# Token groups of 512, 320 and 256 in the feed-forward parts of a hybrid decoder step, and a later place for the last split of h

## The chip, the core and the metric

The kernel runs on one core of a Trainium2 chip, as one program: TensorE (PE, with its weight loads as PEld), VectorE (DVE), ScalarE (ACT), GpSimd (POOL) and SyncE (SP, which issues most of the DMAs). The metric is the device time of one execution in microseconds.

## The reference

One inference step of one decoder layer, for 1024 prompt tokens and 64 sample tokens (8 sequences of 8), width 1024, in float32. The token axis is 1088 long.

```
x = x + 0.5 * swiglu_ffn(x, ffn1_norm, ffn1_w_gate, ffn1_w_up, ffn1_w_down)   # D_FF = 2816
mix = token_mixer(rmsnorm(x, mix_norm))       # RG-LRU heads and gated linear attention
x = x + mix
x = x + cross_attend(x, mem_k, mem_v, xattn_norm, w_cq, w_co)                 # 256 memory tokens
x = x + 0.5 * swiglu_ffn(x, ffn2_norm, ffn2_w_gate, ffn2_w_up, ffn2_w_down)
y = rmsnorm(x, final_norm)

def swiglu_ffn(x, g, w_gate, w_up, w_down):
    h = rmsnorm(x, g)
    return (silu(h @ w_gate) * (h @ w_up)) @ w_down
```

The change touches the two feed-forward parts (ffn1 and ffn2) and the norms that begin and follow them.

## The kernel before

Everything is kept transposed: features on the 128 partitions, tokens along the free axis. `x` stays on the chip as 8 tiles of 128 features by 1088 tokens.

Every large product is made of three matmuls, so that float32 accuracy comes out of a faster format: each operand is split into a rounded half (hi) and a rest (lo), and `split_mm` (L1734) issues hi x hi, hi x lo and lo x hi into the same PSUM bank (L1736 to L1738). The weights are split as they arrive: a DMA brings the raw tile, ScalarE copies it to the hi half (L772), GpSimd subtracts to get the lo half (L696).

A feed-forward part runs over 22 tiles of 128 hidden features, two tiles in a pass, 11 passes (`ITS`). The tokens are cut into three groups (`OFFS`, `NS`: 384, 384 and 320 tokens). A pass on TensorE (`body` in the tensor block, L1798) is:

- six gate and up steps s = 0 to 5, one for each hidden tile and group; each is two accumulations of 8 x 3 matmuls, into one bank for gate and one for up, of four banks in turns. In the first pass the steps go group by group (`ffn_step`), in the others hidden tile by hidden tile, so s = 5 is the second tile's last group;
- the downs: for each group 8 output tiles of 2 x 3 matmuls, in a ring of four PSUM banks. Before a tile is begun, the addition that reads the bank four tiles ago must be done (L1842).

ScalarE applies silu to the gate bank (`step`, L843). VectorE multiplies by the up bank into `hf` (L1296), rounds `hf` to `h_hi` (the cast, L1300), subtracts to get `h_lo` (L1302), and after the six steps adds half of every down tile into `x` (L1310). Each engine takes its instructions in the order in which they are written. The DMAs of the next pass's gate and up weights are issued after step 2 and after step 5, those of the down weights at the pass's end.

During the first feed-forward part's passes the same engines also split the weights of the mixer and of attention and store them in DRAM ("staging"): ScalarE copies (L783), GpSimd subtracts (L701), six tiles a pass in all passes but the last, three behind step 2 and three behind the weights that follow step 5. The second part has no staging.

A norm is made of squares on ScalarE (L810), sums over feature tiles on VectorE (`norm_sum`, L1144 and L1145) or GpSimd (L730 and L732), statistics and spread on TensorE in pieces of 128 tokens (L1763, L1785), a root on ScalarE (L823), a reciprocal (L1137), and rows scaled on VectorE (L1215) that ScalarE rounds (L838) and VectorE subtracts (L1227). In the first pass of a part the norms of groups 1 and 2 go beside the steps of the group before; in the last pass the next norm of group 0 goes beside the downs of groups 1 and 2. The final norm's rows go to `yb` (L1244) and out by DMA.

The wait of the ring that the prediction speaks of, on TensorE:

```
for n in range(3):
    pe.wait_ge(hid_done, ...)
    for m in range(KT):
        if f or not first or KT * n + m >= 4:
            pe.wait_ge(x_added, X + Q * it + KT * n + m - 3)
```

Of the kernel before, what the change touches and what calls it, by code (L numbers as in the profile page):

```python
# [19 lines left out]
P = 128  # L20
# [14 lines left out]
NMAX = 384  # L35
NPROMPT = [384, 384, 256]
# [58 lines left out]
def _norm(kind, n):  # L95
    if kind == "rgo":
        a = Norm(kind, n, 1, 4, NS[n], 1)
    elif kind == "glo":
        a = Norm(kind, n, 4, 1, NS[n], 1)
    elif kind == "mem":  # L100
        a = Norm(kind, n, 1, 8, MEM, 2)
    elif kind == "fin":
        a = Norm(kind, n, 1, 8, NS[n], 1)
    else:
        a = Norm(kind, n, 1, 8, NS[n], 4 if (kind, n) in PAIRED else 2)
# [148 lines left out]
def program(nc, a, out):  # L254
# [4 lines left out]
    with ctx:  # L259
# [11 lines left out]
        sq, o = at("sq", [P, 4, NMAX], o)  # L271
# [15 lines left out]
        sq_c, q = at("sq_c", [P, 4, NMAX], q)  # L287
        sq_d, _ = at("sq_d", [P, 4, NMAX], q)
        a_hi, a_lo = [None] * 3, [None] * 3
        for n in range(3):  # L290
            a_hi[n], o = at(f"a_hi{n}", [P, KT, NS[n]], o, F32R)
            a_lo[n], o = at(f"a_lo{n}", [P, KT, NS[n]], o, F32R)
# [5 lines left out]
        sil, o = at("sil", [P, 2, NMAX], o)  # L298
        sq_b, _ = at("sq_b", [P, 4, NMAX], o - 4 * 2 * NMAX)
        hf, o = at("hf", [P, 2, NMAX], o)  # L300
# [55 lines left out]
        ybuf, o = at("ybuf", [P, 4, NMAX], o)  # L356
        kmem, o2 = at("kmem", [P, KT, MEM], conv_rows)
# [8 lines left out]
        w_al, o = at("w_al", [P, KT, 32], o)  # L366
        w_a2, o = at("w_a2", [P, 2 * P], o)
# [109 lines left out]

        def norm_source(kind, n, q):
# [6 lines left out]
            return (memx if kind == "mem" else x)[:, 4 * q:4 * q + 4, slice(0, N) if kind == "mem" else tokens(n)]  # L485
# [35 lines left out]
        def squares(kind, n, q):  # L521
# [3 lines left out]
            return sq_b if q and (kind == "fin" or (kind, n) in (("ffn1", 0), ("ffn1", 1), ("mix", 0), ("ffn2", 1))) else sq  # L525

        def pair_rows(kind, n, i):
# [3 lines left out]
            return frow[:, 2 * i % 4:2 * i % 4 + 2, TOK - NS[n]:TOK]  # L531

        def pair_halves(kind, n, i):

            hi, lo = (xh[n], xl[n]) if kind == "mix" else (a_hi[n], a_lo[n])
            return hi[:, 2 * i:2 * i + 2, 0:NS[n]], lo[:, 2 * i:2 * i + 2, 0:NS[n]]
# [7 lines left out]
        def _(sp):  # L544
            def load_x_half(h, done):
                sp.dma_start(x[:, 4 * h:4 * h + 4, tokens(0)], a["x"].rearrange("(k p) t -> p k t", p=P)[:, 4 * h:4 * h + 4, tokens(0)])\
                  .then_inc(done, 16)

            def load_x(n):
                sp.dma_start(x[:, :, tokens(n)], a["x"].rearrange("(k p) t -> p k t", p=P)[:, :, tokens(n)]).then_inc(x_in[n], 16)  # L550
# [126 lines left out]
            def store_y(n, rows):  # L677
                sp.dma_start(out["y"].rearrange("(k p) t -> p k t", p=P)[:, rows, tokens(n)], yb[:, rows, tokens(n)]).then_inc(y_stored, 16)
# [81 lines left out]
        def _(act):  # L760
# [79 lines left out]
            def ffn(f):  # L840
                kinds = (("ffn1", "mix"), ("ffn2", "fin"))[f]

                def step(q0, s, first):  # L843
                    _, n = ffn_step(first, s)
                    act.wait_ge(gu_done, f * GATE_UP_STEPS + q0 + s + 1)
                    if f or not first or s >= 2:
                        act.wait_ge(h_done, f * GATE_UP_STEPS + q0 + s - 1)
                    N = NS[n]
                    nc.scalar.activation(sil[:, s % 2, 0:N], ps[:, 4 + 2 * (s % 2), 0:N], ACT.Silu).then_inc(silu_done, 1)  # L849
# [267 lines left out]
        def _(dve):  # L1117
# [37 lines left out]
            def norm_rows(kind, n, between=None):  # L1155
# [5 lines left out]
                for half in range(p.groups * p.rows // 4):  # L1161
                    for r in range(4):
# [5 lines left out]
                        dst = yb[:, row, tokens(n)] if kind == "fin" else rowbuf[:, r, :]  # L1168
# [37 lines left out]
            def pair_scale(kind, n, i):  # L1206
# [6 lines left out]
                for r in range(2):  # L1213
                    c = GAINS[kind] + 2 * i + r
                    ins = nc.vector.scalar_tensor_tensor(out=pair_rows(kind, n, i)[:, r, :], in0=x[:, 2 * i + r, tokens(n)],  # L1215
# [21 lines left out]
            def fin_rows(n, lo, hi):  # L1237

                p = NORMS["fin", n]
                for row in range(lo, hi):  # L1240
# [3 lines left out]
                    ins = nc.vector.scalar_tensor_tensor(out=yb[:, row, tokens(n)], in0=x[:, row, tokens(n)], scalar=vec[:, c:c + 1],  # L1244
# [26 lines left out]
            def ffn(f):  # L1271
# [3 lines left out]
                def body(it, first, last=False):  # L1275
                    q0 = 6 * it
                    for s in range(6):
                        ft, n = ffn_step(first, s)
                        N = NS[n]
# [16 lines left out]
                        nc.vector.tensor_tensor(hf[:, s % 2, 0:N], sil[:, s % 2, 0:N], ps[:, b + 1, 0:N], ALU.mult).then_inc(h_done, 1)  # L1296
                        if f or not first:
                            dve.wait_ge(down_done, X + Q * it - Q + KT * (n + 1))
                        dve.wait_ge(h_done, G + q0 + s + 1)
                        nc.vector.tensor_copy(h_hi[ft][:, tokens(n)], hf[:, s % 2, 0:N]).then_inc(hhi_done, 1)  # L1300
                        dve.wait_ge(hhi_done, G + q0 + s + 1)
                        nc.vector.tensor_tensor(h_lo[ft][:, tokens(n)], hf[:, s % 2, 0:N], h_hi[ft][:, tokens(n)].bitcast(F32), ALU.subtract)\  # L1302
                          .then_inc(hid_done, 1)
                    for n in range(3):
                        def add(m):
                            d = X + Q * it + KT * n + m
                            dve.wait_ge(down_done, d + 1)
                            if f or not first:
                                dve.wait_ge(x_added, d - Q + 1)
                            nc.vector.scalar_tensor_tensor(out=x[:, m, tokens(n)], in0=ps[:, m % 4, 0:NS[n]], scalar=0.5,  # L1310
                                                           in1=x[:, m, tokens(n)], op0=ALU.mult, op1=ALU.add).then_inc(x_added, 1)
# [372 lines left out]
            for n in range(3):  # L1684
# [48 lines left out]
        def _(pe):  # L1733
# [59 lines left out]
            def ffn(f):  # L1793
# [4 lines left out]
                def body(it, first, last=False):  # L1798
                    for s in range(6):
# [10 lines left out]
                        for u in range(2):  # L1810
                            w = 2 * ft + u
                            for k in range(KT):
# [5 lines left out]
                                ins = split_mm(ps[:, 4 + 2 * (s % 2) + u, 0:NS[n]], w_hi_sb[:, w, c], w_lo_sb[:, w, c],  # L1818
# [9 lines left out]
                    for n in range(3):  # L1828
                        pe.wait_ge(hid_done, G + 6 * it + (2 * n + 2 if first else 3 + n + 1))
                        for m in range(KT):  # L1830
# [13 lines left out]
                            for ft in range(2):  # L1844
                                ins = split_mm(ps[:, m % 4, 0:NS[n]], w_hi_sb[:, 4 + ft, c], w_lo_sb[:, 4 + ft, c],
                                               h_hi[ft][:, tokens(n)], h_lo[ft][:, tokens(n)], ft == 0, ft == 1)
# [534 lines left out]
```

## Time and profile before

| | |
|---|---|
| device time, three runs | 2379.21 us median (2378.66 to 2383.64) |
| span of the profiled execution, first to last instruction | 2379.0 us |
| TensorE busy | 2343.7 us, 99% |
| TensorE weight loads busy | 2285.3 us, 96% |
| VectorE busy | 1062.5 us, 45% |
| ScalarE busy | 494.6 us, 21% |
| GpSimd busy | 519.1 us, 22% |
| mean granted clock of TensorE | 0.995 of full speed |
| moved by DMA | 352.50 MB, mean 148 GB/s |

The profiled execution's own time is not recorded apart from its span, which is 0.2 us under the median of the runs. A busy share says that an engine had an instruction in it. Matmuls are pipelined, so that the distance between the starts of two matmuls, not the duration shown, is what one costs.

### The profile page before, as it was taken

What the parts mean: (1) busy time and instruction counts of PE and PEld (TensorE: products, weight loads), DVE (VectorE), ACT (ScalarE), POOL (GpSimd) and SP (SyncE); (2) the same over time, 40 slices, a digit from 0 to 9 for tenths busy, and PEclk for the clock granted to TensorE, in tenths of its full rate; (3) what the DMA queues carried; (4) which work ended last, traced back from release to release, by engine and by line L of the source; (5) the groups of instructions that cost most, each with busy time, mean ns of one, the idle gap of its engine ahead of it and who ended that gap; (6) DMA issues with size and microseconds to landing.
All of it is one profiled execution on the core that took longest, in us unless ns stands there. A gap on an engine that the chain in (4) does not pass through costs nothing. (4 is left out here: it accounts for less than half of the span.)

```text
span 2379.0 us, 36652 instructions
## 1 busy us (share of the span) xinstructions
PE 2343.7 (99%) x14996; PEld 2285.3 (96%) x14996; DVE 1062.5 (45%) x1696; ACT 494.6 (21%) x697; POOL 519.1 (22%) x239
## 2 busy tenths in 40 slices
PE   7999999999999999999999999999999999999998
PEld 7999999999999989899889999799999999999998
DVE  6434334444334574565642423444443344443345
ACT  4222212122211241321410221331111011111101
POOL 2444334344432000000001000022221222221121
PEclk9999999999999999999999999999999999999999
DMA  4554454454452465666678376731101010111112
GB/s 158 213 212 168 159 194 175 151 212 168 159 194 89 156 214 182 212 222 240 231 261 316 145 254 252 276 110 54 53 36 53 35 53 35 53 35 53 35 36 76
DMA packets 89475, 352.50 MB, mean 148 GB/s; under 512 B 8944, under 2 KB 16432, under 8 KB 79152
## 3 DMA queue, kind: packets, MB, share of 16 engines
q1 hardware_dynamic: 89104, 351.12, 40.3%
q8 instruction: 64, 1.05, 0.2%
q10 hardware_dynamic: 288, 0.18, 0.0%
q14 instruction: 19, 0.16, 0.0%
HBM read 280.54 MB, written 70.72 MB: 148 GB/s over the span
## 5 line engine op out<-in xcount | busy, mean ns | idle before, releaser
L1736 PE MATMUL ps<-a_hi,w_sb 128*128 128x384 f32 (+1 forms) x2112 | 691.6, 327 | 6.6 <-DVE a_lo L1227 4.6
L1738 PE MATMUL ps<-a_hi,w_sb 128*128 128x384 f32 (+1 forms) x2112 | 689.9, 327 | 0.0
L1737 PE MATMUL ps<-a_lo,w_sb 128*128 128x384 f32 (+1 forms) x2112 | 689.7, 327 | 0.0
L696 POOL TENSOR_TENSOR w_sb<-w_raw,w_sb 128x1024 fp32r<-128x1024 f32 x132 | 317.7, 2415 | 1066.4 <-ACT w_sb L772 1066.4
L1736 PEld LDWEIGHTS ps<-a_hi,w_sb 128*128 128x128 f32 x2112 | 397.7, 188 | 8.3 <-issue 3.5
L1737 PEld LDWEIGHTS ps<-a_lo,w_sb 128*128 128x128 f32 x2112 | 397.8, 188 | 0.0
L1738 PEld LDWEIGHTS ps<-a_hi,w_sb 128*128 128x128 f32 x2112 | 397.6, 188 | 0.0
L1310 DVE SCALAR_TENSOR_TENSOR x<-ps,x 128x384 f32<-128x384 f32 (+1 forms) x528 | 279.2, 534 | 199.7 <-PE ps L1738 199.7
L1296 DVE TENSOR_TENSOR hf<-sil,ps 128x384 f32<-128x384 f32 x132 | 70.1, 531 | 646.9 <-ACT sil L849 646.9
L1736 PE MATMUL ps<-h_hi,w_sb 128*128 128x384 f32 (+1 forms) x1056 | 344.7, 326 | 0.0
L1738 PE MATMUL ps<-h_hi,w_sb 128*128 128x384 f32 (+1 forms) x1056 | 344.2, 326 | 0.0
L1737 PE MATMUL ps<-h_lo,w_sb 128*128 128x384 f32 (+1 forms) x1056 | 344.1, 326 | 0.0
L849 ACT ACTIVATE sil<-ps 128x384 f32<-128x384 f32 x132 | 62.4, 473 | 1125.8 <-PE ps L1738 1125.7
L1302 DVE TENSOR_TENSOR h_lo<-hf,h_hi 128x384 fp32r<-128x384 f32 x132 | 239.5, 1815 | 4.6
L1736 PEld LDWEIGHTS ps<-h_hi,w_sb 128*128 128x128 f32 x1056 | 198.3, 188 | 0.3 <-DVE x L1310 0.3
L1737 PEld LDWEIGHTS ps<-h_lo,w_sb 128*128 128x128 f32 x1056 | 198.2, 188 | 0.0
L1738 PEld LDWEIGHTS ps<-h_hi,w_sb 128*128 128x128 f32 x1056 | 198.2, 188 | 0.0
L730 POOL TENSOR_TENSOR sq<-sq 128x768 f32<-128x768 f32 (+2 forms) x18 | 31.8, 1769 | 691.9 <-ACT sq L810 691.9
L772 ACT ACTIVATE w_sb<-w_raw 128x1024 fp32r<-128x1024 f32 x132 | 139.1, 1056 | 101.8 <-DMA w_raw<-in_ffn_gate 92.7
L701 POOL TENSOR_TENSOR st_w<-st_raw,st_w 128x1024 fp32r<-128x1024 f32 x60 | 145.2, 2448 | 48.8 <-ACT st_w L783 48.8
L1736 PE MATMUL ps<-mo_hi,w_sb 128*128 128x384 f32 (+1 forms) x384 | 125.7, 327 | 0.7 <-DVE mo_lo L1676 0.7
L1738 PE MATMUL ps<-mo_hi,w_sb 128*128 128x384 f32 (+1 forms) x384 | 125.1, 326 | 0.0
(262 smaller groups left out, 2717.2 us busy)
## 6 DMA issues: line engine op xcount, KB each, us to landing
w_sb<-split SPq DMA_DIRECT2D x148, 1024.0 KB, 5.2
split<-st_w SPq DMA_DIRECT2D x60, 1024.0 KB, 4.1
st_raw<-in_mix_tiles SPq DMA_DIRECT2D x60, 512.0 KB, 5.9
w_raw<-in_ffn_gate SPq DMA_DIRECT2D x44, 512.0 KB, 3.6
w_raw<-in_ffn_up SPq DMA_DIRECT2D x44, 512.0 KB, 4.4
w_raw<-in_ffn_down SPq DMA_DIRECT2D x44, 512.0 KB, 4.3
kc<-in_cache_k SPq DMA_DIRECT2D x5, 1024.0 KB, 8.5
kc<-in_cache_v SPq DMA_DIRECT2D x4, 1024.0 KB, 9.6
```

What stands on the lines that cost most here:

```text
L696: nc.gpsimd.tensor_tensor(w_lo_sb[:, slot_, :], raw[:, slot_, :], w_hi_sb[:, slot_, :].bitcast(F32), ALU.subtract)\
L701: nc.gpsimd.tensor_tensor(st_w[:, j % 3, 1, :], st_raw[:, j % 3, 1, :], st_w[:, j % 3, 0, :].bitcast(F32), ALU.subtract)\
L730: nc.gpsimd.tensor_tensor(buf[:, 0:2, 0:p.N], buf[:, 0:2, 0:p.N], buf[:, 2:4, 0:p.N], ALU.add).then_inc(pool_half, 1)
L772: nc.scalar.activation(w_hi_sb[:, slot_, :], raw[:, slot_, :], ACT.Copy).then_inc(w_hi, 1)
L849: nc.scalar.activation(sil[:, s % 2, 0:N], ps[:, 4 + 2 * (s % 2), 0:N], ACT.Silu).then_inc(silu_done, 1)
L1296: nc.vector.tensor_tensor(hf[:, s % 2, 0:N], sil[:, s % 2, 0:N], ps[:, b + 1, 0:N], ALU.mult).then_inc(h_done, 1)
L1302: nc.vector.tensor_tensor(h_lo[ft][:, tokens(n)], hf[:, s % 2, 0:N], h_hi[ft][:, tokens(n)].bitcast(F32), ALU.subtract)\
L1310: nc.vector.scalar_tensor_tensor(out=x[:, m, tokens(n)], in0=ps[:, m % 4, 0:NS[n]], scalar=0.5, in1=x[:, m, tokens(n)], op0=ALU.mult, op1= ...
L1736: nc.tensor.matmul(dst, w_h, x_h, start=start, stop=False)
L1737: nc.tensor.matmul(dst, w_h, x_l, start=False, stop=False)
L1738: return nc.tensor.matmul(dst, w_l, x_h, start=False, stop=stop)
```

## The change

The feed-forward parts and the final norm get groups of their own, 512, 320 and 256 tokens (`FOFFS`, `FNS`, `ftokens`); the mixer and attention keep 384, 384 and 320. All three products are still made for every group. Buffers are laid out anew: `sil` is one buffer of 512 instead of two of 384, so that ScalarE's silu waits for the multiplication of the step before; the second half of the squares of the first group has a buffer of its own (`sq_e`). The loads of `x` and the stores of `y` are cut at the new groups. Of ffn2's norms, those of groups 0 and 1 now wait for the attention output of one more token group, and VectorE sums group 1's first squares behind tile 6 instead of tile 4. On VectorE the cast and the subtraction of step 5 are issued behind the additions of group 0 and ahead of those of group 1. The core of the diff (the same edit in many places stands once):

```
+FOFFS = [0, 512, 832]
+FNS = [512, 320, 256]
+FMAX = 512
...
-        sq, o = at("sq", [P, 4, NMAX], o)
+        sq, o = at("sq", [P, 4, FMAX], o)
...
-        sil, o = at("sil", [P, 2, NMAX], o)
-        hf, o = at("hf", [P, 2, NMAX], o)
+        sil, o = at("sil", [P, FMAX], o)
+        hf, o = at("hf", [P, 2, FMAX], o)
...
+        def ftokens(n):
+            return slice(FOFFS[n], FOFFS[n] + FNS[n])
...
-                eng.wait_ge(evicted, FIRST["co", n] + 8)
+                eng.wait_ge(evicted, FIRST["co", min(n + 1, 2)] + (4 if n == 1 else 8))
...
+            if q and (kind, n) in (("ffn1", 0), ("fin", 0)):
+                return sq_e
...
+                    elif (kind, n) == ("ffn2", 1):
+                        act.wait_ge(evicted, FIRST["co", 2] + 8)
...
-                    if f or not first or s >= 2:
-                        act.wait_ge(h_done, f * GATE_UP_STEPS + q0 + s - 1)
+                    if f or not first or s >= 1:
+                        act.wait_ge(h_done, f * GATE_UP_STEPS + q0 + s)
...
+                    def hidden(s, ft, n):
+                        if f or not first:
+                            dve.wait_ge(down_done, X + Q * it - Q + KT * (n + 1))
+                        dve.wait_ge(h_done, G + q0 + s + 1)
+                        nc.vector.tensor_copy(h_hi[ft][:, ftokens(n)], hf[:, s % 2, 0:FNS[n]]).then_inc(hhi_done, 1)
+                        dve.wait_ge(hhi_done, G + q0 + s + 1)
+                        nc.vector.tensor_tensor(h_lo[ft][:, ftokens(n)], hf[:, s % 2, 0:FNS[n]], h_hi[ft][:, ftokens(n)].bitcast(F32), ALU.subtract)\
+                          .then_inc(hid_done, 1)
...
-                        nc.vector.tensor_tensor(hf[:, s % 2, 0:N], sil[:, s % 2, 0:N], ps[:, b + 1, 0:N], ALU.mult).then_inc(h_done, 1)
...
+                        nc.vector.tensor_tensor(hf[:, s % 2, 0:N], sil[:, 0:N], ps[:, b + 1, 0:N], ALU.mult).then_inc(h_done, 1)
+                        if s < 5:
+                            hidden(s, ft, n)
                     for n in range(3):
+                        if n == 1:
+                            hidden(5, 1, 2)
+
                         def add(m):
...
-                    if n == 2 and j == 4:
+                    if n == 2 and j == 6:
                         norm_sum("ffn2", 1, 0)
...
-                                ins = split_mm(ps[:, 4 + 2 * (s % 2) + u, 0:NS[n]], w_hi_sb[:, w, c], w_lo_sb[:, w, c],
+                                b = 4 + 2 * (s % 2) + u
+                                ins = split_mm(ps[:, b, 0:FNS[n]], w_hi_sb[:, w, c], w_lo_sb[:, w, c],
                                                a_hi[n][:, k, :], a_lo[n][:, k, :], k == 0, k == KT - 1)
```

## Rows read from the trace of the kernel before

**Rows 1.** Busy time of each engine in one repeated pass: busy us (instructions), granted clock, DMA.

```profile
499.75:570.85 71.10, 71.10 (x435) 71.10 (x434) 29.87 (x42) 14.44 (x18) 28.85 (x12) 1.00 0.47 177
```

**Rows 2.** Timeline of TensorE, second part: start us, us, engine, line, operation.

```profile
1909.95 0.34 PE L1736 MATMUL ps<-h_hi,w_sb 128*128 128x384 f32 x1
...
1926.62 0.31 PE L1736 MATMUL ps<-h_hi,w_sb 128*128 128x320 f32 x1
```

**Rows 3.** Timeline of TensorE, memory keys (256 columns) and memory values (512).

```profile
1188.96 0.29 PE L1736 MATMUL ps<-xm_hi,w_sb 128*128 128x256 f32 x1
...
1191.35 0.28 PE L1738 MATMUL ps<-xm_hi,w_sb 128*128 128x256 f32 x1
...
1234.09 0.39 PE L1902 MATMUL ps<-w_sb,xm_hi 128*128 128x512 f32 x1
...
1236.81 0.39 PE L1902 MATMUL ps<-w_sb,xm_hi 128*128 128x512 f32 x1
```

**Rows 4.** Timeline of GpSimd, two repeated passes of the first part.

```profile
486.11 2.39 POOL L696 TENSOR_TENSOR w_sb<-w_raw,w_sb 128x1024 fp32r<-128x1024 f32 x1 [0.97 <-ACT w_sb L772]
...
509.32 7.11 POOL L701 TENSOR_TENSOR st_w<-st_raw,st_w 128x1024 fp32r<-128x1024 f32 x3
...
580.24 7.12 POOL L701 TENSOR_TENSOR st_w<-st_raw,st_w 128x1024 fp32r<-128x1024 f32 x3
```

**Rows 5.** Timeline of VectorE in the first of these passes.

```profile
486.17 2.74 DVE L1302 TENSOR_TENSOR h_lo<-hf,h_hi 128x384 fp32r<-128x384 f32 x1
...
508.29 0.56 DVE L1310 SCALAR_TENSOR_TENSOR x<-ps,x 128x384 f32<-128x384 f32 x1 [0.39 <-PE ps L1738]
```

**Rows 6.** Timelines of VectorE and of GpSimd in the first pass.

```profile
24.39 0.95 DVE L1144 TENSOR_TENSOR sq_b<-sq_b 128x768 f32<-128x768 f32 x1
25.37 2.64 DVE L1145 TENSOR_TENSOR sq_b<-sq_b 128x384 f32<-128x384 f32 x1
...
65.98 0.75 DVE L1300 CAST h_hi<-hf 128x384 fp32r<-128x384 f32 x1
...
24.43 5.83 POOL L696 TENSOR_TENSOR w_sb<-w_raw,w_sb 128x1024 fp32r<-128x1024 f32 x2 [8.89 <-ACT w_sb L772]
...
61.73 7.27 POOL L701 TENSOR_TENSOR st_w<-st_raw,st_w 128x1024 fp32r<-128x1024 f32 x3 [7.60 <-ACT st_w L783]
```

**Rows 7.** Timelines of ScalarE, VectorE and TensorE at the start.

```profile
5.71 1.48 ACT L810 ACTIVATE sq<-x 128x1536 f32<-128x1536 f32 x1 [2.42 <-DMA x<-in_x]
7.96 1.48 ACT L810 ACTIVATE sq_b<-x 128x1536 f32<-128x1536 f32 x1 [0.76 <-DMA x<-in_x]
9.35 2.23 ACT L772 ACTIVATE w_sb<-w_raw 128x1024 fp32r<-128x1024 f32 x2
...
9.47 0.96 DVE L1144 TENSOR_TENSOR sq_b<-sq_b 128x768 f32<-128x768 f32 x1 [0.69 <-ACT sq_b L810]
10.46 0.56 DVE L1145 TENSOR_TENSOR sq_b<-sq_b 128x384 f32<-128x384 f32 x1
...
21.06 1.95 DVE L1227 TENSOR_TENSOR a_lo<-frow,a_hi 128x768 fp32r<-128x768 f32 x2
...
18.07 0.66 PE L1736 MATMUL ps<-a_hi,w_sb 128*128 128x384 f32 x1 [3.28 <-DVE a_lo L1227]
```

**Rows 8.** Start of the second part: timelines of GpSimd and TensorE, then one window.

```profile
1575.13 5.00 POOL L696 TENSOR_TENSOR w_sb<-w_raw,w_sb 128x1024 fp32r<-128x1024 f32 x2 [8.14 <-ACT w_sb L772]
...
1577.98 0.83 PE L1763 MATMUL ps<-cst,sq_b 128*128 128x1 f32 x6 [1.10 <-DVE sq_b L1145]
...
1580.00:1584.00 4.00, 3.82 (x12) 3.82 (x13) 1.47 (x3) 2.06 (x3) 0.13 (x1) 0.50 0.01 2
```

**Rows 9.** Timeline of VectorE at the end.

```profile
2356.46 0.61 DVE L1244 SCALAR_TENSOR_TENSOR yb<-x,vec,ps 128x384 f32<-128x384 f32 x1 [1.03 <-PE ps L1785]
...
2363.45 0.48 DVE L1310 SCALAR_TENSOR_TENSOR x<-ps,x 128x320 f32<-128x320 f32 x1
2369.19 5.83 DVE L1244 SCALAR_TENSOR_TENSOR yb<-x,vec,ps 128x384 f32<-128x384 f32 x12
```

More of the change, by code:

```diff
@@ L102, in _norm @@
     elif kind == "fin":
-        a = Norm(kind, n, 1, 8, NS[n], 1)
+        a = Norm(kind, n, 1, 8, FNS[n], 1)
     else:
-        a = Norm(kind, n, 1, 8, NS[n], 4 if (kind, n) in PAIRED else 2)
+        a = Norm(kind, n, 1, 8, (FNS if kind in ("ffn1", "ffn2") else NS)[n], 4 if (kind, n) in PAIRED else 2)
     a.index = len(NORMS)
@@ L286, in program @@
         yb, q = at("yb", [P, KT, TOK], operands)
-        sq_c, q = at("sq_c", [P, 4, NMAX], q)
-        sq_d, _ = at("sq_d", [P, 4, NMAX], q)
+        sq_c, q = at("sq_c", [P, 4, FNS[2]], q)
+        sq_d, q = at("sq_d", [P, 4, FNS[2]], q)
+        sq_e, sq_e_end = at("sq_e", [P, 4, FNS[0]], q)
         a_hi, a_lo = [None] * 3, [None] * 3
-        for n in range(3):
-            a_hi[n], o = at(f"a_hi{n}", [P, KT, NS[n]], o, F32R)
-            a_lo[n], o = at(f"a_lo{n}", [P, KT, NS[n]], o, F32R)
+        a_hi[0], o = at("a_hi0", [P, KT, FNS[0]], o, F32R)
+        a_both, o = at("a_both", [P, 2, KT, FNS[2]], o, F32R)
+        a_hi[2], a_lo[2] = a_both[:, 0], a_both[:, 1]
+        a_hi[1], o = at("a_hi1", [P, KT, FNS[1]], o, F32R)
+        assert q >= o
+        a_lo[1], o = at("a_lo1", [P, KT, FNS[1]], o, F32R)
+        assert sq_e_end <= o
+        a_lo[0], o = at("a_lo0", [P, KT, FNS[0]], o, F32R)
         h_hi, h_lo = [None] * 2, [None] * 2
@@ L476, in tokens, with group @@
             return slice(OFFS[n], OFFS[n] + NS[n])
+        def ftokens(n):
+            return slice(FOFFS[n], FOFFS[n] + FNS[n])
+        def group(kind, n):
+            return ftokens(n) if kind in ("ffn1", "ffn2", "fin") else tokens(n)
         def norm_source(kind, n, q):
@@ L484, in norm_source @@
                 return osb[:, :, 0:N]
-            return (memx if kind == "mem" else x)[:, 4 * q:4 * q + 4, slice(0, N) if kind == "mem" else tokens(n)]
+            return (memx if kind == "mem" else x)[:, 4 * q:4 * q + 4, slice(0, N) if kind == "mem" else group(kind, n)]
         GATE_UP_STEPS = 6 * ITS
@@ L524, in squares @@
                 return (sq_c, sq_d)[q]
-            return sq_b if q and (kind == "fin" or (kind, n) in (("ffn1", 0), ("ffn1", 1), ("mix", 0), ("ffn2", 1))) else sq
+            if q and (kind, n) in (("ffn1", 0), ("fin", 0)):
+                return sq_e
+            return sq_b if q and (kind == "fin" or (kind, n) in (("ffn1", 1), ("mix", 0), ("ffn2", 1))) else sq
         def pair_rows(kind, n, i):
@@ L530, in pair_rows @@
                 return sq[:, 2 * i % 4:2 * i % 4 + 2, 0:NS[n]]
[L531 removed]
+            return frow[:, 2 * i % 4:2 * i % 4 + 2, TOK - FNS[n]:TOK]
         def pair_halves(kind, n, i):
[L535 to L536 removed]
+            hi, lo, N = (xh[n], xl[n], NS[n]) if kind == "mix" else (a_hi[n], a_lo[n], FNS[n])
+            return hi[:, 2 * i:2 * i + 2, 0:N], lo[:, 2 * i:2 * i + 2, 0:N]
         def rows_apart(kind, n):
@@ L677, in store_y @@
             def store_y(n, rows):
-                sp.dma_start(out["y"].rearrange("(k p) t -> p k t", p=P)[:, rows, tokens(n)], yb[:, rows, tokens(n)]).then_inc(y_stored, 16)
+                sp.dma_start(out["y"].rearrange("(k p) t -> p k t", p=P)[:, rows, ftokens(n)], yb[:, rows, ftokens(n)]).then_inc(y_stored, 16)
             for n in range(3):
@@ L1167, in norm_rows @@
                         c = gain + (0 if kind == "glo" else row)
-                        dst = yb[:, row, tokens(n)] if kind == "fin" else rowbuf[:, r, :]
+                        dst = yb[:, row, ftokens(n)] if kind == "fin" else rowbuf[:, r, :]
                         ins = nc.vector.scalar_tensor_tensor(out=dst, in0=norm_source(kind, n, half)[:, r, :],
@@ L1214, in pair_scale @@
                     c = GAINS[kind] + 2 * i + r
-                    ins = nc.vector.scalar_tensor_tensor(out=pair_rows(kind, n, i)[:, r, :], in0=x[:, 2 * i + r, tokens(n)],
+                    ins = nc.vector.scalar_tensor_tensor(out=pair_rows(kind, n, i)[:, r, :], in0=x[:, 2 * i + r, group(kind, n)],
                                                          scalar=vec[:, c:c + 1], in1=bank("rb", kind, n, 0)[:, 0:p.N],
@@ L1243, in fin_rows @@
                     c = GAINS["fin"] + row
-                    ins = nc.vector.scalar_tensor_tensor(out=yb[:, row, tokens(n)], in0=x[:, row, tokens(n)], scalar=vec[:, c:c + 1],
+                    ins = nc.vector.scalar_tensor_tensor(out=yb[:, row, ftokens(n)], in0=x[:, row, ftokens(n)], scalar=vec[:, c:c + 1],
                                                          in1=bank("rb", "fin", n, 0)[:, 0:p.N], op0=ALU.mult, op1=ALU.mult)
```

32 lines of the change are left out of this document (13 added, 19 removed).

## The prediction

> **What bounds it now.** I read the windows of one repeated pass of the feed-forward loop first. A pass lasts 71.10 us and TensorE is busy for all of it, at full granted clock [rows 1]. The timeline of TensorE then gives the price of a matmul as the distance between starts, since the shown ends are modelled. In the downs, 96 matmuls of 384 columns lie between 1909.95 and 1926.62, 173.6 ns each [rows 2]. The memory stage has the same product at 256 columns, 20 steps from 1188.96 to 1191.35, 119.5 ns, and at 512, 12 steps from 1234.09 to 1236.81, 226.7 ns [rows 3]. The three lie on one line, 0.418 ns a column plus about 13 ns, so 320 columns cost 146.6. A pass is 144 matmuls at each of the three widths: 144 x (173.6 + 173.6 + 146.6) = 71.1 us, the pass as measured. So the repeated passes stream and wait for nothing. What TensorE loses lies at the edges: the start, the two first passes, the two last passes and the end.
>
> **The change, part by part.** I make the sum against the profiled span of 2379.0 us; the median of the runs is 2379.2.
>
> The widths. A pass after is 144 x (226.7 + 146.6 + 119.5) = 71.0 us. Count and columns are the same and the price is a line, so this term is 0. What moves is where the columns stand: group 0 takes 10.88 us per step or per eight downs instead of 8.32, group 1 takes 7.04 instead of 8.32, group 2 takes 5.76 instead of 7.04.
>
> The moved split (repeated passes). Before, the cast and the subtraction of the last step stand before the additions, when GpSimd is idle. After, they stand behind the eighth addition of group 0. In the pass shown the downs begin at 499.74 (the eighth addition starts at 508.29, and it starts 8.55 us into the downs [rows 5]). With 2.56 us more in group 0 it starts at 11.1 us into the downs and lasts about 0.6 before the next can start. The cast comes at 11.7. In the second part GpSimd is done by then, since it has only two weight splits there. In the first part it runs three splits for the staging right behind: 509.32 for 7.11 us, 9.6 to 16.7 us into the downs, each 2.37 us [rows 4]; the other repeated passes have it within 0.4 us of that, as at 580.24, which is 9.4 into its downs. So the cast falls into the first of three.
>
> What happens then is in the rows. A subtraction asked for beside a GpSimd split lasts 2.74 us, until 0.41 us after the split's end: 486.17 against 486.11 for 2.39 [rows 4, 5]. A cast that was asked for inside a run of three lasted 0.75 and slipped in between two of them (65.98 against 61.73) [rows 6]. And when GpSimd is the one that waits, it is next: its split, asked for at 24.43 behind a sum of 24.39, made the next sum last 2.64 instead of 0.56 [rows 6]. So the waiting side takes the port. In the case here the cast slips in at the end of the first split (about 12.1, until 12.4), the second split takes the port, the subtraction waits for it until 14.7 and ends near 15.0, and the first addition of group 1 ends near 15.45. Queued behind the subtraction are all additions of group 1, and TensorE waits for the first of them: the fifth tile of group 1 uses its bank again, at 10.88 + 4 x 0.88 = 14.4. It stands 1.05 us, and the additions (0.45 each against 0.88 a tile) catch up at once. The nine repeated passes have the staging behind their last step: 9 x 1.05 = +9.5 us. Bounds: 0 if the subtraction is also let through, 3.4 each (30 us) if the cast has to wait for the second split and the subtraction for the third.
>
> The Trainium skill ("SBUF — State Buffer", Who interferes with whom) states that VectorE and GpSimd share one pair of SBUF ports under an exclusive lock that the loser waits out for a whole instruction, and that an instruction of VectorE with two SBUF inputs, or a cast, takes part while one with a single SBUF input does not. The rows above agree, with 2.74 us for a subtraction and 0.56 for an addition out of PSUM beside the same run; without such a lock this term would be 0 and the sum 2386.5.
>
> The start. The halves of x are 1024 KB instead of 768. Their squares wait for the DMA at 5.71 and 7.96, 786 kB in 2.25 us [rows 7], so the second lands 1.4 us later. On the way to the first matmul (18.07, behind a subtraction) the squares cost 0.4 more, the two sums 0.4, statistics and spread with four pieces instead of three 0.85, four scaled rows and a subtraction 0.8: +3.9. The pairs then come each 2.66 us instead of 2.04 (the fourth is ready at 23.0, the end of 21.06 + 1.95 [rows 7]), which adds 1.3 by the fourth, and the 30 matmuls behind it 1.6: +6.8 at the end of the first step. Of this 2.56 comes back as narrower groups and 0.4 is a wait for GpSimd that falls away: +3.85. Then the port. The sum of 768 columns is asked for at 9.47 and the weight copy, which frees GpSimd's split, at 9.35 [rows 7]; the second sum (0.56 us) started at 10.46, just when GpSimd did. With 1024 columns the first sum lasts 1.22, GpSimd asks inside it, and by rows 6 it goes next: the second sum loses 2.15. I take +6.0, bounds 3.85 and 6.5.
>
> The first passes. The last group's rows are shorter, but the cover is too: steps 2 and 3 are 7.04 instead of 8.32. In the first part the fifth step after is 1.3 us shorter and its successor waits for an h that stands behind three staging copies on ScalarE: +1.0 (0 to 3, by whether a split catches the subtraction there). In the second part, without those copies, 0 (-0.3 to +1).
>
> The last pass of the first part. Between the end of group 0 and the mixer's spread lie groups 1 and 2's first tile, 7.76 us instead of 9.20, while group 0 is 2.56 longer: the spread is 1.1 later. The first statistics are asked for at 14.4 and the sum is ready at 14.85: +0.45, and 0.2 at the spread. VectorE's eight narrower additions return 0.5: +1.3 (0.5 to 2).
>
> The start of the second part. TensorE waits for statistics at 1577.98 and for GpSimd's two splits (1575.13 for 5.00 us) and then runs at half clock, 0.50 granted between 1580 and 1584 [rows 8]. All of that hangs on the statistics in the middle of the first step. Half a step is now 5.44 instead of 4.16 us, and the squares are 0.2 shorter: the 2.75 us of waiting become 1.35. If so short a wait leaves the clock at 2.4 GHz, 12 matmuls at 320 ns instead of 174 and six small ones are saved too, 2.6. I take -4.0, bounds -4.4 and -1.4. ffn2's second group is squared later, behind more evictions, but 14 us ahead of its use: 0.
>
> The end. The final norm's first squares wait for the moved split (12.6 into the downs), last 1.9, and its sum 1.95: 16.5, where TensorE asks at 14.4: +2.05. With 1.1 for the shorter cover and 0.85 for wider statistics and spread the first row starts 4.0 later. Eight rows and eight additions alternate from 2356.46 to the last addition at 2363.45 [rows 9], 0.93 a pair; 512 and 256 columns make it 1.055: +1.0. Behind them, squares, a sum, and the rows (5.83 us for twelve [rows 9]) of narrower groups return 1.8. Sum +3.2 (2 to 4).
>
> Together 0 + 9.5 + 6.0 + 1.0 + 1.3 - 4.0 + 0 + 3.2 = +17.0, so 2396.
>
> **Rivals.** A: VectorE gets the port at every hand-over (as the cast of 65.98 did). Then neither the passes (-9.5), nor the start (-2.15), nor the first pass (-1.0) pays, and the time is 2383, within 0.2% of before and so not slower. It decides where the subtraction ends before about 14.0 into the downs. The sum at 25.37 speaks against it. B: GpSimd's next split is ahead of the cast as well: 3.4 us each, 9 x 2.35 more, 2417. The cast of 65.98 speaks against. The same section of the Trainium skill says that issue order decides; by that rule a split that stands ready in GpSimd's queue before the cast would go first, which is B. C: matmuls of 512 columns are dearer in the loop than in the memory stage. There are 144 x 22 = 3168 of them; 4 ns each would give 2409. Nothing in rows 3 asks for it. D: they are cheaper by over 7 ns, which would make the kernel faster than 2374; rows 3 show no such step.
>
> **Chances.** Forecast 56%, A 20%, B 11%, C 7%, D 3%, and 3% for a gain at the edges that I do not see. The likeliest case alone, with the bounds of its edge terms, spans 2390 to 2403. To leave out no more than two in ten, the range goes from 2382 to 2414, which takes in A and C and comes near B. 0.2% is 4.8 us, about what a measurement of this kernel tells from no change. A lies mostly inside it: same 18%, slower 77%, faster 5%.
>
> **What would show it.** Right: in the first part, in nine passes, a subtraction of h of 256 columns that lasts over 2 us in the middle of the downs, and a TensorE wait for x of about 1 us a pass, none in the second part; passes of 72.1 and 71.0 us; a first matmul near 24; no half clock near 1583. Wrong: passes of 71.0 in the first part (A), of 74 (B), or longer ones in the second part as well (C).

## The result and the profile after

The changed kernel takes 2401.22 us (median of 4 runs, 2397.05 to 2404.91) against 2380.04 us in the same comparison: ratio 1.008, 95% interval [1.0062, 1.0097]. It is 21 us slower; 17 had been forecast. The profiled execution took 2402.86 us, its span is 2401.0, 22.0 above the span before.

Where the 22.0 us lie is read by dividing both spans at the same matmuls of TensorE's timeline: the first one, the first of the downs in a pass, the mixer's first and the second part's first. All columns are us of profiled executions.

| kernel | first matmul | to first downs | nine passes | last downs to mixer | mixer | second part to its downs | last downs to end |
|---|---|---|---|---|---|---|---|
| before | 18.07 | 55.09 | 639.90 | 27.06 | 756.38 | 57.97 | 42.50 |
| changed | 23.95 | 55.14 | 650.03 | 28.60 | 756.62 | 55.95 | 48.59 |

The first pass of downs (71.1) and the ten passes of the second part (711.00) are the same in both and left out. The differences, in the order of the columns, are +5.9, +0.1, +10.1, +1.5, +0.2, -2.0 and +6.1.

The windows of the changed kernel, one repeated pass of each part, with the columns of [rows 1] (length, busy us of PE, PEld, DVE, ACT and POOL, granted clock, DMA share, GB/s):

```profile
439.09:511.23 72.14, 71.37 (x435) 65.43 (x434) 27.54 (x42) 14.44 (x18) 29.86 (x12) 1.00 0.46 174
1712.49:1783.59 71.10, 71.10 (x434) 65.42 (x433) 27.60 (x42) 8.76 (x12) 14.97 (x6) 1.00 0.13 44
```

The second part streams as before, with its widest matmuls; the first part loses a microsecond a pass. Timelines of GpSimd, VectorE and TensorE in the first of these two passes, whose downs begin at 439.09, answer to [rows 4, 5]:

```profile
444.15 4.78 POOL L715 TENSOR_TENSOR w_sb<-w_raw,w_sb 128x1024 fp32r<-128x1024 f32 x2 [6.44 <-ACT w_sb L791]
448.88 7.37 POOL L720 TENSOR_TENSOR st_w<-st_raw,st_w 128x1024 fp32r<-128x1024 f32 x3
...
450.20 0.69 DVE L1341 SCALAR_TENSOR_TENSOR x<-ps,x 128x512 f32<-128x512 f32 x1 [0.58 <-PE ps L1769]
450.81 0.63 DVE L1305 CAST h_hi<-hf 128x256 fp32r<-128x256 f32 x1
451.47 2.52 DVE L1307 TENSOR_TENSOR h_lo<-hf,h_hi 128x256 fp32r<-128x256 f32 x1
453.91 2.29 DVE L1341 SCALAR_TENSOR_TENSOR x<-ps,x 128x320 f32<-128x320 f32 x5
...
453.37 0.31 PE L1769 MATMUL ps<-h_hi,w_sb 128*128 128x320 f32 x1
454.45 0.41 PE L1767 MATMUL ps<-h_hi,w_sb 128*128 128x320 f32 x1 [0.77 <-DVE x L1341]
```

GpSimd's run of three splits begins 9.8 us into the downs. The cast, asked for at 11.7, takes 0.63, the subtraction behind it 2.52 until 14.9, and only then comes the first addition of group 1, for which TensorE stands 1.08 - 0.15 = 0.93 us. The matmul behind the wait takes 0.25 us to the next start (454.45 to 454.70) instead of 0.15. Together these are the 72.14 - 71.10 of the window. The other eight repeated passes show the same: the subtraction takes 2.51 or 2.52 us in all nine, and TensorE stands between 0.93 and 1.11 us.

The start, answering to [rows 7]: the second sum stands beside GpSimd's first weight split.

```profile
12.57 2.71 DVE L1167 TENSOR_TENSOR sq_e<-sq_e 128x512 f32<-128x512 f32 x1
...
12.30 5.19 POOL L715 TENSOR_TENSOR w_sb<-w_raw,w_sb 128x1024 fp32r<-128x1024 f32 x2 [11.85 <-ACT w_sb L791]
...
23.95 0.77 PE L1767 MATMUL ps<-a_hi,w_sb 128*128 128x512 f32 x1 [4.04 <-DVE a_lo L1249]
```

The start of the second part and the end, answering to [rows 8, 9]: TensorE's timeline at its two waits, the windows behind them (columns as above), and the first row of the final norm.

```profile
1599.17 0.50 PE L1767 MATMUL ps<-a_hi,w_sb 128*128 128x512 f32 x1 [1.29 <-POOL w_sb L715]
...
2369.01 0.69 PE L1794 MATMUL ps<-cst,sq 128*128 128x1 f32 x5 [2.03 <-DVE sq L1167]
...
1600.00:1604.00 4.00, 4.00 (x14) 3.14 (x14) 1.81 (x3) 1.03 (x2) 0.00 (x0) 0.60 0.01 2
...
2372.00:2378.00 6.00, 6.00 (x27) 6.00 (x26) 1.88 (x5) 0.44 (x2) 0.00 (x0) 0.50 0.00 0
...
2379.30 0.75 DVE L1266 SCALAR_TENSOR_TENSOR yb<-x,vec,ps 128x512 f32<-128x512 f32 x1 [1.43 <-PE ps L1816]
```

Two things differ from the forecast here: the clock still falls at 1600, and it falls again, to 1.2 GHz, in the last downs from 2371 to 2378. The kernel before ran at 2.4 GHz in its last downs:

```profile
2356.00:2362.00 6.00, 6.00 (x45) 6.00 (x45) 5.54 (x12) 3.53 (x3) 4.90 (x4) 1.00 0.20 73
```

### The profile page after: what moved, and what is told of

It is laid out like the page before. It is cut to its first block and busy times, and to the rows that moved or that the text cites. A ratio compares the mean times of both kernels' runs of the same rounds, so it can differ in the third digit from the quotient of the medians.

```text
span 2401.0 us, 36654 instructions
## 1 busy us (share of the span) xinstructions
PE 2350.4 (98%) x14996; PEld 2163.5 (90%) x14996; DVE 1018.9 (42%) x1696; ACT 493.6 (21%) x697; POOL 535.2 (22%) x239
## 3 DMA queue, kind: packets, MB, share of 16 engines
q8 instruction: 64, 1.05, 0.2%
## 5 line engine op out<-in xcount | busy, mean ns | idle before, releaser
L1767 PE MATMUL ps<-a_hi,w_sb 128*128 128x320 f32 (+1 forms) x1408 | 494.9, 351 | 6.1 <-DVE a_lo L1249 4.0
L1768 PE MATMUL ps<-a_lo,w_sb 128*128 128x320 f32 (+1 forms) x1408 | 493.4, 350 | 0.0
L1769 PE MATMUL ps<-a_hi,w_sb 128*128 128x320 f32 (+1 forms) x1408 | 493.1, 350 | 0.0
L1329 DVE TENSOR_TENSOR hf<-sil,ps 128x512 f32<-128x512 f32 (+1 forms) x132 | 70.3, 533 | 705.1 <-ACT sil L871 705.1
L1341 DVE SCALAR_TENSOR_TENSOR x<-ps,x 128x512 f32<-128x512 f32 (+2 forms) x528 | 279.4, 534 | 202.3 <-PE ps L1769 200.2
L1767 PE MATMUL ps<-h_hi,w_sb 128*128 128x512 f32 (+2 forms) x1056 | 348.2, 330 | 8.4 <-DVE x L1341 8.4
L1768 PE MATMUL ps<-h_lo,w_sb 128*128 128x512 f32 (+2 forms) x1056 | 346.5, 328 | 0.0
L1769 PE MATMUL ps<-h_hi,w_sb 128*128 128x512 f32 (+2 forms) x1056 | 346.3, 328 | 0.0
L1767 PEld LDWEIGHTS ps<-a_hi,w_sb 128*128 128x128 f32 x1408 | 265.5, 189 | 35.3 <-issue 4.3
L1769 PEld LDWEIGHTS ps<-a_hi,w_sb 128*128 128x128 f32 x1408 | 265.2, 188 | 28.3
L1768 PEld LDWEIGHTS ps<-a_lo,w_sb 128*128 128x128 f32 x1408 | 265.7, 189 | 27.6
L1767 PE MATMUL ps<-a_both,w_sb 128*128 128x256 f32 x704 | 199.8, 284 | 2.2 <-DVE a_both L1249 1.6
L1768 PE MATMUL ps<-a_both,w_sb 128*128 128x256 f32 x704 | 199.2, 283 | 0.0
L1769 PE MATMUL ps<-a_both,w_sb 128*128 128x256 f32 x704 | 199.2, 283 | 0.0
L1307 DVE TENSOR_TENSOR h_lo<-hf,h_hi 128x512 fp32r<-128x512 f32 (+1 forms) x132 | 193.4, 1465 | 4.5
```

Of the source, the lines that this page charges most:

```text
L1307: nc.vector.tensor_tensor(h_lo[ft][:, ftokens(n)], hf[:, s % 2, 0:FNS[n]], h_hi[ft][:, ftokens(n)].bitcast(F32), ALU.subtract)\
L1329: nc.vector.tensor_tensor(hf[:, s % 2, 0:N], sil[:, 0:N], ps[:, b + 1, 0:N], ALU.mult).then_inc(h_done, 1)
L1341: nc.vector.scalar_tensor_tensor(out=x[:, m, ftokens(n)], in0=ps[:, m % 4, 0:FNS[n]], scalar=0.5, in1=x[:, m, ftokens(n)], op0=ALU.mult, o ...
L1767: nc.tensor.matmul(dst, w_h, x_h, start=start, stop=False)
L1768: nc.tensor.matmul(dst, w_h, x_l, start=False, stop=False)
L1769: return nc.tensor.matmul(dst, w_l, x_h, start=False, stop=stop)
```

## The experiments

The theory: the passes lose their time because the moved subtraction and GpSimd's run of three staging splits want the same port, so that the order on VectorE and the neighbour on GpSimd both matter and the sizes do not. The rivals: the sizes, or the place behind the additions by itself. Each was timed beside the kernel before on the same chip; medians are given with the ratio to it and its 95% interval.

**e1, the split ahead again.** The order undone, the sizes kept.

```diff
-                        if s < 5:
-                            hidden(s, ft, n)
+                        hidden(s, ft, n)
...
-                        if n == 1:
-                            hidden(5, 1, 2)
```

> The changed kernel with its group sizes, but the last step's split of h stands ahead of the first group's additions again. If the loss of the repeated passes is the subtraction behind GpSimd's staging run, the nine passes of the first part fall from 72.23 us to 71.10 (-10.2) and no subtraction of 256 columns lasts over 1 us there; at the end the final norm's squares start 0.7 earlier, so TensorE's 2.2 us of waiting shrink to about 1.5 (-1 to -4, by whether the clock still falls): 2388, between 2385 and 2391. Rival: the sizes do it (tiles of 320 columns leave the additions too little room whatever stands ahead of them): passes stay at 72.2 and the time near 2400.

2387.24 us, 1.0026 [1.0016, 1.0035]. The nine passes take 639.90. The window of one of them:

```profile
436.96:508.06 71.10, 71.10 (x434) 65.42 (x433) 25.47 (x42) 14.45 (x18) 29.64 (x12) 1.00 0.47 177
```

So the sizes cost nothing in the passes, and the rival falls. The end takes 44.96 us here; e3 below, with the later squares and the same clock, 45.69.

**e2, the move alone**, in the kernel before with 384, 384 and 320.

```diff
+                    def hidden(s, ft, n):
...
-                        nc.vector.tensor_copy(h_hi[ft][:, tokens(n)], hf[:, s % 2, 0:N]).then_inc(hhi_done, 1)
...
+                        if s < 5:
+                            hidden(s, ft, n)
                     for n in range(3):
+                        if n == 1:
+                            hidden(5, 1, 2)
```

> The kernel before with its groups of 384, 384 and 320 and only the last step's split of h moved behind the first group's additions. Port theory: the cast is asked for about 9.1 us into the downs, beside a weight split that ends at 9.8; the subtraction is then behind the first staging split (until 12.2) and ends near 12.6; TensorE wants the first addition of group 1 at 12.5 and gets it near 13.1: 0.65 us in each of nine passes of the first part, none in the second; the end about 0.7 later. Together +6.5: 2386, ratio 1.0027. Rival (the loss belongs to the new sizes): no change, 2380.

2389.68 us, 1.0032 [1.002, 1.0044]. Nine passes take 647.66, +0.86 each where 0.65 was expected; the second part's 711.00. VectorE and GpSimd in the pass whose downs begin at 288.79:

```profile
297.81 1.15 DVE L1283 CAST h_hi<-hf 128x320 fp32r<-128x320 f32 x1
298.99 2.56 DVE L1285 TENSOR_TENSOR h_lo<-hf,h_hi 128x320 fp32r<-128x320 f32 x1
301.47 1.47 DVE L1319 SCALAR_TENSOR_TENSOR x<-ps,x 128x384 f32<-128x384 f32 x3
...
294.00 4.78 POOL L696 TENSOR_TENSOR w_sb<-w_raw,w_sb 128x1024 fp32r<-128x1024 f32 x2 [8.12 <-ACT w_sb L772]
298.74 5.06 POOL L701 TENSOR_TENSOR st_w<-st_raw,st_w 128x1024 fp32r<-128x1024 f32 x2
```

The cast waits for the end of a weight split (1.15), the subtraction for the whole of the staging split behind it. It ends at 301.55, 12.76 into the downs, 0.2 later than expected. So the move costs the passes their time with the old sizes too. The total is 3.7 over the expected 2386. Of the profiled span, 10.2 longer than before, 7.8 are the nine passes and 1.1 the end (43.63); 1.6 are the mixer (757.95), which the edit leaves alone.

**e3, the staging later.** Now VectorE's order is the changed one, and GpSimd waits.

```diff
                     if f == 0:
+                        pool.wait_ge(hid_done, 6 * it + 6)
                         for j in range(3, 6):
                             stage_low(it, j)
```

> The changed kernel, with GpSimd's three staging splits behind the downs' start made to wait until the last split of h is done. Port theory: the subtraction of 256 columns lasts 0.43 us again, nine passes of 71.1, 10.2 us less: 2391 (2388 to 2394), although the split of h still stands behind the additions. Rival (the place of the split in VectorE's order costs the time, with or without GpSimd): 2401. A new loss would be staging that comes too late for the next pass, seen as passes over 71.1 with TensorE waiting for weights.

2389.14 us, 1.0035 [1.0022, 1.0048]; nine passes 639.90. The same place in VectorE's order, without a neighbour:

```profile
303.70 0.28 DVE L1306 CAST h_hi<-hf 128x256 fp32r<-128x256 f32 x1
304.02 0.42 DVE L1308 TENSOR_TENSOR h_lo<-hf,h_hi 128x256 fp32r<-128x256 f32 x1
304.37 1.06 DVE L1342 SCALAR_TENSOR_TENSOR x<-ps,x 128x320 f32<-128x320 f32 x2
...
304.61 7.16 POOL L720 TENSOR_TENSOR st_w<-st_raw,st_w 128x1024 fp32r<-128x1024 f32 x3 [2.84 <-DVE h_lo L1308]
```

0.42 us in place of 2.52. The additions stand just as late in the order as in the changed kernel, and nothing is lost. It takes both, the place and the neighbour.

**e4, the second sum first**, at the start.

```diff
                 before = f * FFN_TILES
+                if f == 0:
+                    pool.wait_ge(summed, 2)
                 for k in range(4):
```

> The changed kernel, with GpSimd's first weight split made to wait until the second sum of the first norm is done. Port theory: the second sum lasts 0.69 us instead of 2.71, the statistics and the first matmul come 2.0 us earlier (near 21.95 instead of 23.95), and GpSimd's two splits, 0.9 later, are still done by 18.5: 2399, 2 us under the changed kernel. Rival (another wait sets the start, such as the row pairs or the weights): the first matmul moves by less than 0.5 and the time stays at 2401.

2399.65 us, 1.0076 [1.0063, 1.0089]. The difference to the changed kernel is too small for the medians; the trace shows it. Second sum, GpSimd's splits and first matmul:

```profile
12.38 0.69 DVE L1169 TENSOR_TENSOR sq_e<-sq_e 128x512 f32<-128x512 f32 x1
...
13.15 4.65 POOL L715 TENSOR_TENSOR w_sb<-w_raw,w_sb 128x1024 fp32r<-128x1024 f32 x2 [12.70 <-DVE sq_e L1169]
...
21.74 0.77 PE L1769 MATMUL ps<-a_hi,w_sb 128*128 128x512 f32 x1 [4.04 <-DVE a_lo L1251]
```

2.0 us of the sum go, and the first matmul comes 2.2 earlier. What is left, 21.74 against 18.07 [rows 7], is +3.7, near the +3.85 that the prediction worked out for the wider group itself; its parts were not measured one by one.

**e5, the final statistics later.** Additions of group 1 go ahead of the final norm's sums, and TensorE asks later. The excerpt has TensorE's side:

```diff
-                            if last and n == 1 and m == 4:
+                            if last and (n, m) == ((1, 7) if f else (1, 4)):
...
-                            if last and n == 1 and m == 6:
+                            if last and (n, m) == ((2, 4) if f else (1, 6)):
...
-                            if last and n == 2 and m == 1:
+                            if last and (n, m) == ((2, 6) if f else (2, 1)):
```

> The changed kernel, with the final norm's work for group 0 put later in the last pass: three additions of group 1 ahead of the first sum, three more ahead of the second, one between its two halves; TensorE asks for the statistics at tile 7 of group 1 and tile 4 of group 2 and spreads at tile 6 of group 2; the rows come behind six additions. If the 6.2 us that the end costs are TensorE's wait of 2.2 us and the stretch at half clock that follows it, both go, the clock stays at 1.00 until the last down, and the end is 5.5 us shorter: 2395.5. Rival (VectorE's rows and additions set the end, whatever TensorE does): less than 1.5 us are gained, 2400.

2397.88 us, 1.0078 [1.0064, 1.0091]. The wait of 2.03 us is gone, but the end takes 46.15 us, not 43. TensorE's timeline and its clock in the last downs:

```profile
2376.51 0.80 PE L1810 MATMUL ps<-cst,sq 128*128 128x1 f32 x6 [1.74 <-POOL sq L751]
...
2366.00:2372.00 6.00, 6.00 (x52) 6.00 (x50) 5.47 (x12) 1.28 (x1) 0.00 (x0) 1.00 0.00 0
2372.00:2378.00 6.00, 4.26 (x37) 4.10 (x37) 1.79 (x5) 3.53 (x4) 3.96 (x4) 1.00 0.01 3
```

A new wait, for GpSimd's sum of the next norm (1.74 us), took the old one's place. The experiment doesn't tell what the wait is worth. It showed a full clock at the end, but so did two kernels that left the wait as it was, which settles the end better: e3 and e4 have the changed kernel's code there, with waits of 2.04 and 2.03. In e3 the clock stays:

```profile
2357.07 1.02 PE L1795 MATMUL ps<-cst,sq 128*128 128x1 f32 x8 [2.04 <-DVE sq L1168]
...
2354.00:2360.00 6.00, 3.96 (x31) 3.73 (x29) 4.96 (x8) 4.02 (x3) 0.00 (x0) 1.00 0.00 0
2360.00:2366.00 6.00, 6.00 (x48) 5.84 (x48) 3.38 (x8) 2.70 (x3) 1.48 (x1) 1.00 0.00 0
```

Its end takes 45.69 us, that of e4 45.70, that of the changed kernel 48.59. So the change costs 45.7 - 42.5 = 3.2 us at the end, and the fall of the clock 2.9 more in that execution.

**e6, the weight copies first**, at the start of the second part.

```diff
-                            norm_squares("ffn2", 1, (1,))
                         ffn_prep(f, 0, 2)
                         ffn_prep(f, 0, 3)
+                        if f:
+                            norm_squares("ffn2", 1, (1,))
```

> The changed kernel, with ScalarE's copies of the third and fourth weight tile of the second part put ahead of the second squares of group 1. If TensorE's 1.5 us of waiting after the first step are GpSimd's two weight splits (1594.12 for 5.00 us), which wait for these copies, they are done by 1593, the wait goes, and the half clock that follows it (0.50 from 1600 to 1602) goes too: 3.5 us less, 2397.7. Rival (the statistics or an h take the wait's place): under 1 us less, 2401.

2397.72 us, 1.0084 [1.007, 1.0098]. That the median meets the expectation is luck: e10 below, the changed kernel unedited, has a lower one. The trace shows what the edit does. GpSimd's splits of the third and fourth tile now lie early in the first step, which begins at 1582.76:

```profile
1583.07 2.40 POOL L715 TENSOR_TENSOR w_sb<-w_raw,w_sb 128x1024 fp32r<-128x1024 f32 x1 [1.11 <-ACT w_sb L791]
1586.75 2.37 POOL L715 TENSOR_TENSOR w_sb<-w_raw,w_sb 128x1024 fp32r<-128x1024 f32 x1 [1.28 <-ACT w_sb L791]
```

TensorE has no wait there and the clock stays at 1.00. The second part's first downs come after 52.97 us instead of 55.95; e10 parts this into 1.4 for the wait and 1.6 for the clock. At the end, whose code is the changed kernel's, the clock does fall here, behind a wait of 2.04, and the end takes 47.28 us: 1.6 over e3 and e4, where 2.9 were lost in the first profile.

**e10, the changed kernel again**, unedited, to see what its spread is.

> The changed kernel once more, unedited, to see what its spread from 2397 to 2405 is. If the waits are fixed by the program and only the clock's answer to them differs from execution to execution, every stage of the trace without a clock below 1.00 lasts what it lasted before (nine passes 650, end 45.7 without and 48.6 with a stretch at half clock), and the times lie between 2396 and 2405. Rival (the waits themselves differ): the nine passes or the start move by more than 1.5 us.

2396.64 us (2395.92 to 2402.27), 1.0071 [1.0057, 1.0085]. Nine passes 649.46, first matmul 24.14, both within the 1.5 us that the rival needed. The start of the second part has the same wait as the first profile, to the hundredth, and no fall of the clock. The end has its wait, a fall behind it, and takes 48.59 again. Both in turn:

```profile
1600.23 0.50 PE L1767 MATMUL ps<-a_hi,w_sb 128*128 128x512 f32 x1 [1.29 <-POOL w_sb L715]
...
1600.00:1604.00 4.00, 3.77 (x20) 3.24 (x21) 1.91 (x4) 2.09 (x3) 0.18 (x1) 1.00 0.01 2
...
2368.51 1.02 PE L1794 MATMUL ps<-cst,sq 128*128 128x1 f32 x8 [2.04 <-DVE sq L1167]
...
2372.00:2376.00 4.00, 4.00 (x17) 4.00 (x18) 0.76 (x2) 0.26 (x1) 0.00 (x0) 0.50 0.00 0
```

The second part reaches its downs in 54.40 us where the first profile took 55.95. These two waits come with the program; whether the clock falls behind one differs from execution to execution, and with it the time.

**e7, four mends together**: e3, e4, e5 and e6.

> The changed kernel with four mends together: staging behind the split of h, the second sum ahead of GpSimd's first split, the final statistics later, and the weight copies ahead of the squares. If these are separate terms: -10.2 - 2.0 - 5.5 - 3.5 = -21, 2380, the time of the kernel before. If they overlap or one mend disturbs another, more than 2385.

2385.25 us, 1.0025 [1.0015, 1.0034]. Passes 639.90, first matmul 21.86 and second part 52.97 are as in the single runs. The median is 5 us over the expected 2380 and just past the 2385 of the rival: the terms don't add up as put. The largest miss is e5's again: the end takes 46.26 where 48.59 - 5.5 = 43.1 was expected, 3.2 more. The rest of the 5 is not traced: the profiled execution, at 2383.48, is the fastest of the eleven.

**e11, the groups mended**: e1, e4 and e6, with the end as it is.

> The changed kernel's groups of 512, 320 and 256 with the last split of h ahead of the additions, the second sum ahead of GpSimd's first split, and the weight copies ahead of the squares: what the groups cost by themselves. Against the kernel before with the same copies (2376.3): start +3.8, first pass -0.3, last pass of the first part +1.5, start of the second part +0.3, end +2.5, streaming 0; together +7.8, less 1.2 for what lies in other waits: 2382 to 2384. Rival (the wide groups gain in streaming once the waits are gone): under 2376.

2386.04 us, 1.0022 [1.0013, 1.0031], above the expectation by 2. Its profile has the end with a falling clock (47.85; e1, with the same code there, 44.96). Without that, 2385.1 - 2.9 = 2382.2 us of span remain. Against e8 below: first matmul 21.91 to 17.94, last downs to mixer 28.61 to 27.06, second part to its downs 52.94 to 52.71, and the end, 44.96 without the fall to 42.50. These are +4.0, +1.5, +0.2 and +2.5, near the terms expected, with both at 71.10 in the repeated passes. The wide groups gain nothing in streaming that could pay for this.

**e8, the kernel before with the weight copies first**: the edit of e6, in the kernel before.

> The kernel before, with ScalarE's copies of the third and fourth weight tile of the second part ahead of the second squares of group 1. The splits on GpSimd then end before the squares, the second sum (2.73 us beside them) lasts 0.56, TensorE's 2.75 us of waiting at 1577.98 and the half clock behind it (about 2.6) go: 2374.6, ratio 0.9977. Rival (the time comes back at the next norm or at the end): 2380.

2376.34 us, 0.9985 [0.9976, 0.9994]: a little faster than both kernels. VectorE's second sum and the window in which the clock had been 0.50 [rows 8]:

```profile
1577.17 0.56 DVE L1146 TENSOR_TENSOR sq_b<-sq_b 128x384 f32<-128x384 f32 x1
...
1580.00:1584.00 4.00, 4.00 (x27) 4.00 (x26) 2.32 (x5) 2.66 (x3) 0.00 (x0) 1.00 0.01 2
```

The second part reaches its downs in 52.71 us, 5.3 less than before. The span is only 3.3 shorter, mostly because the mixer, which the edit leaves alone, took 758.03 in this execution against 756.38.

**e9, two mends**: e8 with group 1's spread moved ahead at the end.

```diff
             norm_stats("fin", 1, (1,))
-            norm_stats("fin", 2, (0,))
             norm_spread("fin", 1)
+            norm_stats("fin", 2, (0,))
...
             norm_scale("fin", 1)
+            fin_rows(1, 0, 1)
             norm_sum("fin", 2, 1)
-            fin_rows(1, 0, 4)
+            fin_rows(1, 1, 4)
...
-            norm_squares("fin", 2)
+            norm_squares("fin", 2, (0,))
             norm_root("fin", 1)
+            norm_squares("fin", 2, (1,))
```

> The kernel before with the weight copies ahead of the squares, as in the run of that name, and the end in another order: the root and the spread of group 1's final norm ahead of group 2's second squares and first statistics, one row of group 1 ahead of group 2's second sum. If the rows at the end wait for that spread (first row 30.45 us into the last downs, 1.5 us behind the second sum of VectorE), they start near 28.4 and the end is 0.7 us shorter: 2375.6. Rival (the second squares set the end): 2376.3, no change against that run.

2376.91 us, 0.9986 [0.9977, 0.9995], and an end of 42.41 against 42.50. The first row came 1.7 us earlier, 28.8 into the last downs. But only four rows stand ahead of group 2's reciprocal; the other twelve begin 32.59 into the downs, in e8 32.64. The rival holds: group 2's chain sets the end.

## Why the prediction was right

Sum and mechanism held, and most of what the sum is off by is the clock. Term by term, the forecast against the differences of the table:

- **Streaming 0**: 71.10 a pass in the second part, and in e1 and e3 in the first as well. 512 columns cost no more in the loop than in the memory stage, and no less (rivals C and D fall).
- **The moved split +9.5**: +10.1. It went as forecast: the cast got in at the end of the first staging split, the subtraction stood for the second until 14.9, TensorE waited. A pass lost 10.13 / 9 = 1.13 us where 1.05 was worked out; the 0.1 that the first matmul behind the wait takes longer was not in the sum. Rival A (VectorE is let through at every hand-over) and B (the cast too has to stand) fall with the durations 2.52 and 0.63. The prediction set the addition of [rows 5] beside GpSimd's run, although that one ends before the run of [rows 4] begins. The changed kernel bears it out all the same: its five additions of 320 columns take 2.29 us beside the third staging split. The Trainium skill ("SBUF — State Buffer", Who interferes with whom) has issue order decide. The trace agrees if an instruction counts as issued when its engine begins with it: the cast was asked for at 11.7, ahead of GpSimd's second split, which begins at about 12.2, and went first; the subtraction was asked for behind that and went second. I had read the same rule as saying that a split waiting in the queue is ahead, which is B.
- **The start and the first pass +7.0**: +5.9. The start by itself was right: first matmul 23.95 for "near 24", and e4 shows the port's part of it (2.0 for 2.15). The +1.0 for the first pass didn't come: from the first matmul to the downs it is 55.14 against 55.09 (54.80 in e1, e3 and e4). The step that failed is the wait of the fifth step's successor, which was to add 1.0. Between the starts of matmuls, beyond their price, TensorE loses 0.70 us there and lost nothing before; but the fifth step's own wait, for rows of the norm, is 0.59 where it was 0.80, so that the two grew by 0.5 together. And the stretch has 30 small matmuls of the norms in place of 36, 0.11 us each, which the sum had not counted.
- **The last pass of the first part +1.3**: +1.5.
- **The start of the second part -4.0**: -2.0. The wait fell from 2.75 us to 1.29, as worked out (1.35). That the clock then stays was put as a condition, and here it wasn't met: the sign "no half clock near 1583" failed, 1600 being the same place in this kernel. In e10, e3, e4 and e5 it was met, with 54.4 us, that is -3.6; in e1 it was not, with 55.98.
- **The end +3.2**: +6.1, outside its bounds of 2 to 4. This term was mis-sized, for a part that I didn't think of: the wait of 2.05 us that I had forecast (2.03 in the trace) can be followed by a fall of the clock, as [rows 8] show for another wait. Without it e3 and e4 measure 3.2. That this is the forecast to the tenth is partly luck. In e3 the first row starts 24.0 us into the last downs, 4.1 later than before (4.0 forecast), but from there to the last addition it is 0.5 more (1.0), and what follows returns 1.4 (1.8).

Of the 5.0 us by which 22.0 exceeds 17.0, 2.9 and 1.6 are the clock's two falls: without them the span would be 2396.5, where the sum, made in spans, gave 2396.0. (A run's time is 1.8 to 1.9 us above its span, 2402.86 to 2401.0 for the changed kernel, so that the same sum as a time is nearer 2398 than the 2396 of the forecast.) How near the median comes depends on how many executions have such falls: the changed kernel is 21.2 us over the kernel before in the first four runs and 16.8 in the five of e10, with the same code. The lowest of these nine, 2395.9 and 2396.4, have a mean granted clock of 0.997 in place of the 0.994 of the two profiled ones; that they had neither fall is likely, but they left no trace to show it.

What stays open is why the clock falls behind a wait of 1.29 or 2.03 us in one execution and not in the next. No run was made to tell the two apart.

## What to carry to other kernels

An instruction that is moved past idle time of its own engine can land beside another engine's run: look up what that engine does in the microseconds around the new place, and ask who gets the shared port at each hand-over. A wait of 1 us in each of nine passes was the largest single term, 10.1 of 22.0 us, and it went away with a change of either engine's order. When a wait of TensorE of a microsecond or two is left in or added, price the fall of the clock behind it as well, as an either-or, and not by the one profile that happens to show it or not.

## What the runs showed that I had not expected

- The same wait, to the hundredth of a microsecond, with and without a fall of the clock behind it: 1.29 us with 0.60 granted in the next 4 us in one execution and 1.00 in another; 2.04 us with 0.50 in e10 and with 1.00 in e3. Each fall costs 1.6 to 2.9 us.
- In nine passes with a wait of 0.9 to 1.1 us each the clock stays at 1.00.
- The mixer, which no run edits, took 755.2 to 758.3 us. The shortest (e7) has a granted clock of 0.50 for 3 us of it in all, the longest (e10) for 10; the profile of the kernel before, at 756.4, has it for 7. That is as much as several of the terms weighed here, and a difference of profiled spans has to leave it out.
- A cast asked for inside a GpSimd split lasts until that split is over (0.63 to 0.82 us in the nine passes of the changed kernel, against 0.28 in e3), and the subtraction right behind it waits for a whole one (2.52 against 0.42), because by then GpSimd has begun its next. In e2 it is the same with 320 columns: 1.15 and 2.56.
